# Splitting the weights on VectorE alone instead of on VectorE and GpSimd

### Which function is being tuned?

```python
def first_block(x, p, ...):          # two layers
    for i in range(DEPTH):
        h = rmsnorm(x, norm_mix[i])
        z = h @ w_in[i]
        ...
        y_a = nsa_mixer(...) @ w_up_nsa[i]
        y_b = retention(rq, rk, rv, rg) @ w_up_ret[i]
        mix = jax.nn.sigmoid(merge_a) * y_a + jax.nn.sigmoid(merge_b) * y_b
        x = x + mix @ w_out[i]
        h = rmsnorm(x, norm_mlp[i])
        x = x + jnp.square(jax.nn.relu(h @ w_ff1[i])) @ w_ff2[i]
        gate = jax.nn.sigmoid(rmsnorm(x, norm_ple[i]) @ w_ple_gate[i])
        x = x + gate * (p[i] @ w_ple[i])

def second_block(x, meta_tokens, ...):   # two layers, with 16 more tokens in front
    for layer in range(DEPTH):
        h = _rmsnorm(h_res, ln1_g[layer])
        proj = h @ w_in[layer]
        ...                              # three kinds of attention: out_a, out_b, out_c
        merged = (gates[:, :, 0] * (out_a @ wb_a.T)
                  + gates[:, :, 1] * (out_b @ wb_b.T)
                  + gates[:, :, 2] * (out_c @ wb_c.T))
        h_res = h_res + merged @ w_out[layer]
        h2 = _rmsnorm(h_res, ln2_g[layer])
        h_res = h_res + jnp.square(jax.nn.relu(h2 @ w_ff1[layer])) @ w_ff2[layer]
```

### Which lines change?

GpSimd's step of the split is taken out. VectorE's step covers all 1024 columns of a half, and one semaphore takes the place of the two that TensorE and the loads waited for. The position of the step in VectorE's order is as before.

```diff
-def lo_cut(u, half):
-
-    n = unit_columns(u) // 2
-    return half * n, half * n + n * TO_DVE // UNIT // 2 * 2, half * n + n
...
 def vector_program(nc, m, s, plan):
...
     def lo(u, half):
         slot = u % NSPL
-        begin, cut, _ = lo_cut(u, half)
+        n = unit_columns(u) // 2
+        cols = slice(half * n, half * n + n)
         yield from vec.wait_ge(s.hi_made, (u, half))
-        i = tt(m.lo[:, slot, begin:cut], m.raw[:, u % NRAW, begin:cut], m.hi[:, slot, begin:cut].bitcast(F32), ALU.subtract)
-        i.then_inc(*s.lo_made_v((u, half)))
+        i = tt(m.lo[:, slot, cols], m.raw[:, u % NRAW, cols], m.hi[:, slot, cols].bitcast(F32), ALU.subtract)
+        i.then_inc(*s.lo_made((u, half)))
...
 def gpsimd_program(nc, m, s, plan):
...
-    def lo(u, half):
-        slot = u % NSPL
-        _, cut, end = lo_cut(u, half)
-        yield from pool.wait_ge(s.hi_made, (u, half))
-        i = tt(m.lo[:, slot, cut:end], m.raw[:, u % NRAW, cut:end], m.hi[:, slot, cut:end].bitcast(F32), ALU.subtract)
-        i.then_inc(*s.lo_made_p((u, half)))
...
     def wait_weights(u, low):
         if low:
-            yield from pe.wait_ge(s.lo_made_v, (u, 1))
-            yield from pe.wait_ge(s.lo_made_p, (u, 1))
+            yield from pe.wait_ge(s.lo_made, (u, 1))
...
         if u >= NRAW:
-            yield from sp.wait_ge(s.lo_made_v, (u - NRAW, 1))
-            yield from sp.wait_ge(s.lo_made_p, (u - NRAW, 1))
+            yield from sp.wait_ge(s.lo_made, (u - NRAW, 1))
```

More of the change, by code:

```diff
@@ L40 @@
 N_UNITS = 2 * UNITS1 + 2 * UNITS2
-TO_DVE = 1152
 GB = (0, 1, 2)
@@ L229, in __init__ @@
         self.f_hi, self.cmp_s, self.logged = new("f_hi"), new("cmp_s"), new("logged")
-        self.lo_made_v, self.evac_v, self.sums_v, self.h_lo, self.x_done = map(
-            new, ("lo_made_v", "evac_v", "sums_v", "h_lo", "x_done"))
+        self.lo_made, self.evac_v, self.sums_v, self.h_lo, self.x_done = map(
+            new, ("lo_made", "evac_v", "sums_v", "h_lo", "x_done"))
         self.normed, self.maxed, self.factored, self.scaled_v, self.copied_v, self.act_lo_v = map(
@@ L236, in __init__ @@
         self.f_lo, self.turned_v, self.cmp_v, self.small_v = map(new, ("f_lo", "turned_v", "cmp_v", "small_v"))
-        self.lo_made_p, self.sums_p, self.squared_p, self.scaled_p, self.act_lo_p = map(
-            new, ("lo_made_p", "sums_p", "squared_p", "scaled_p", "act_lo_p"))
+        self.sums_p, self.squared_p, self.scaled_p, self.act_lo_p = map(new, ("sums_p", "squared_p", "scaled_p", "act_lo_p"))
         self.mixed, self.cmp_p, self.gains_p, self.roped_p, self.small_p = map(
@@ L2393, in rope_norm @@
         tt(v, v, m.rot2[rows, :, rope_first(layer, which, n):], ALU.add).then_inc(*s.roped_p((which, layer, n)))
-    do = {"lo": lo, "chunk": chunk, "start_meta": start_meta, "evac": evac, "z_sum": z_sum, "nsa_hidden": nsa_hidden,
+    do = {"chunk": chunk, "start_meta": start_meta, "evac": evac, "z_sum": z_sum, "nsa_hidden": nsa_hidden,
           "nsa_scores": nsa_scores, "nsa_apply": nsa_apply, "ret_gate": ret_gate, "mix": mix, "p_split": p_split,
```

### Where does the old version spend its time?

How to read it: one execution, slowest core, us unless ns; L and a number is a source line. 1 busy time by engine, 2 the same in 40 slices (tenths; PEclk the granted TensorE clock), 3 DMA queues, 4 the chain that set the end, 5 groups by cost and what they waited for, 6 DMA issues and landing times.

```text
span 2044.7 us, 37031 instructions
## 1 busy us (share of the span) xinstructions
PE 1929.5 (94%) x15282; PEld 1811.1 (89%) x15282; DVE 1232.2 (60%) x1794; ACT 980.8 (48%) x1696; POOL 1017.3 (50%) x872
## 2 busy tenths in 40 slices
PE   5999999998999999998999999899999999899999
PEld 5879899998879899997989878899999888789999
DVE  5466677657465677656465546677545654467753
ACT  3554544435454544435554556444335555554442
POOL 4344766655343766654432323666545233356663
PEclk9999999999999999999999999999999999899999
DMA  7423444544513454553422322345444223234453
GB/s 294 166 83 141 148 171 170 194 181 174 216 64 139 151 184 181 189 186 117 152 104 83 124 83 104 143 167 186 165 162 148 104 85 122 83 124 165 177 194 124
DMA packets 46087, 304.09 MB, mean 149 GB/s; under 512 B 6368, under 2 KB 9184, under 8 KB 9696
## 3 DMA queue, kind: packets, MB, share of 16 engines
q1 hardware_dynamic: 41792, 290.59, 39.3%
q10 hardware_dynamic: 4128, 11.14, 1.5%
HBM read 300.10 MB, written 1.05 MB: 147 GB/s over the span
## 4 chain that ended last, share of the span: by engine, by line
PE 63%; DVE 13%; issue 9%; ACT 8%; POOL 6%; ACTq 1%; DVEq 0%; POOLq 0%
PE ps L940 52%; DVE units_lo L1850 3%; ACT units_hi L1448 3%; POOL tmp L2306 2%; PE ps L1326 2%; POOL units_lo L2283 2%; ACT e L1589 1%; PE ps L1295 1%; DVE h_lo L1868 1%; DVE tmp L1920 1%; PE ps L1242 1%; POOL merge L2310 1%; ACT ff_hi L1515 1%; DVE small L2044 1%; PE ps L1267 1%
## 5 line engine op out<-in xcount | busy, mean ns | idle before, releaser
L2283 POOL TENSOR_TENSOR units_lo<-raw_units,units_hi 128x448 fp32r<-128x448 f32 (+2 forms) x548 | 741.2, 1369 | 480.1 <-ACT units_hi L1448 479.8
L1448 ACT ACTIVATE units_hi<-raw_units 128x1024 fp32r<-128x1024 f32 (+2 forms) x548 | 557.8, 1039 | 181.3 <-PE ps L940 147.4
L1850 DVE TENSOR_TENSOR units_lo<-raw_units,units_hi 128x576 fp32r<-128x576 f32 (+2 forms) x548 | 598.8, 1104 | 71.4 <-ACT units_hi L1448 70.8
L940 PE MATMUL ps<-h_hi,units_hi 128*128 128x256 f32 (+1 forms) x2512 | 390.6, 293 | 27.5 <-ACT units_hi L1448 20.1
L940 PE MATMUL ps<-h_hi,units_lo 128*128 128x256 f32 (+1 forms) x2512 | 375.7, 287 | 14.6 <-DVE units_lo L1850 7.7
L940 PE MATMUL ps<-h_lo,units_hi 128*128 128x256 f32 (+1 forms) x2512 | 369.3, 284 | 10.1 <-DVE h_lo L1868 9.0
L940 PEld LDWEIGHTS ps<-h_hi,units_hi 128*128 128x128 f32 x2512 | 335.7, 191 | 45.8 <-ACT units_hi L1448 20.1
L940 PEld LDWEIGHTS ps<-h_hi,units_lo 128*128 128x128 f32 x2512 | 332.9, 191 | 24.5 <-DVE units_lo L1850 15.6
L940 PEld LDWEIGHTS ps<-h_lo,units_hi 128*128 128x128 f32 x2512 | 329.7, 189 | 13.0 <-DVE h_lo L1868 11.0
L2306 POOL TENSOR_TENSOR tmp<-tmp 128x256 f32<-128x256 f32 (+1 forms) x128 | 101.8, 796 | 145.8 <-ACT ff_hi L1515 145.8
L1958 DVE TENSOR_TENSOR ff_lo<-tmp,ff_hi 128x256 fp32r<-128x256 f32 (+1 forms) x128 | 114.7, 896 | 80.8 <-POOL tmp L2306 80.7
(11 more groups left out here) (377 smaller groups left out, 2443.9 us busy)
## 6 DMA issues: line engine op xcount, KB each, us to landing
raw_units<-in_stream SPq DMA_DIRECT2D x274, 1024.0 KB, 4.8
w_k<-in_w ACTq DMA_DIRECT2D x4, 1024.0 KB, 6.7
w_v<-in_w ACTq DMA_DIRECT2D x4, 1024.0 KB, 14.1
consts<-in_consts SPq DMA_DIRECT2D x1, 1136.0 KB, 14.0
x_res<-in_x SPq DMA_DIRECT2D x1, 1024.0 KB, 6.0
out_x<-x_res SPq DMA_DIRECT2D x8, 128.0 KB, 5.2
consts<-in_consts ACTq DMA_DIRECT2D x1, 928.0 KB, 6.2
merge<-merge ACTq DMA_DIRECT2D x8, 68.2 KB, 2.1
```

The costliest lines, as they stand in the source:

```text
L940: i = matmul(out, stationary, moving, start=start and at == 0, stop=stop and at == len(passes) - 1, skip_group_check=True)
L1448: i = activation(m.hi[:, slot, cols], m.raw[:, u % NRAW, cols], ACT.Copy)
L1850: i = tt(m.lo[:, slot, begin:cut], m.raw[:, u % NRAW, begin:cut], m.hi[:, slot, begin:cut].bitcast(F32), ALU.subtract)
L2283: i = tt(m.lo[:, slot, cut:end], m.raw[:, u % NRAW, cut:end], m.hi[:, slot, cut:end].bitcast(F32), ALU.subtract)
```

### How fast was the old version?

| | before |
|---|---|
| time, median of three | 2040.15 us |
| profiled execution, time | 2046.05 us |
| profiled execution, span | 2044.7 us |
| TensorE matmul busy | 1929.5 us (94%) |
| VectorE busy | 1232.2 us (60%) |
| GpSimd busy | 1017.3 us (50%) |
| ScalarE busy | 980.8 us (48%) |
| TensorE's mean granted clock | 0.98 of full speed |

### What did the forecast say?

The prediction took TensorE, busy 94% of the span, to bound the kernel. Terms of 6.6 us (GpSimd's part), 8 us (mix's lower parts) and some 6 us (shorter chains) made about 20 us, to 2020 us, range 1998 to 2044 us.

### Faster or slower?

The edit saved 2.4% of the run time.

The changed kernel takes 1993.51 us (median, 1990.68 to 1993.62), the kernel before 2040.47 us beside it: a ratio of 0.9755, 95% interval 0.9731 to 0.9779. The two profiled executions, one of each kernel, differ by 55.4 us (span 2044.7 to 1989.3 us).

A forecast was written before the change was run, and what follows sets the result against it.

The forecast's parts named there:

- its cost on VectorE: VectorE's split of a half unit: 0.75 us undisturbed, 1.70 us disturbed for 576 columns; 1.20 us estimated for all 1024.
- 60 to 130 us of split: VectorE's work over 548 splits: 660 to 730 us forecast instead of 598.8 us, with VectorE under 65% busy.
- the 8.6 us of waits for VectorE's part: TensorE's waits for VectorE's part of the weights: 8.6 us before, forecast to stay about as they are.
- the direct wait for GpSimd's part: TensorE's waits for GpSimd's part of the weights: all 6.6 us forecast to go.
- The term for the mix's lower parts: TensorE's 15.5 us of waits for the mix's lower parts on GpSimd, whose queue also holds splits: 8 us forecast to go.
- The 6 us for shorter chains: Chains through GpSimd's squares, sums and gates: forecast to shorten and return some 6 us more, an estimate.
- The way to the other side: VectorE's in-order queue: work behind undisturbed splits 0.45 to 0.6 us later; at 50 places on TensorE's path, about 2060 us.
- the gain of 20 us: Whole kernel: the terms for TensorE's waits and GpSimd's chains together forecast about 20 us, 1%, less.

### Why was the prediction wrong in size and right in direction?

**The main cause.** GpSimd's piece of the split, its 448 of each 1024 columns of the weights' lower parts, blocked VectorE. With it, VectorE's 576 columns took 1104 ns in the mean, and 766 ns when GpSimd had no piece and VectorE's share was left at 576 columns (the lower parts of the other 448 were not made anew). In sum the split fell from 598.8 to 417.1 us, which alone is 182 us of VectorE's time; with the other operations that were held up, VectorE was busy for 1232.2 us with GpSimd's piece and for 940.5 us without it. So 448 columns on GpSimd cost VectorE 292 us, and VectorE itself needs 246 us to do them (1186.1 - 940.5). The sharing did not even relieve the engine that it was meant to relieve. In time: without GpSimd's piece and without added columns the kernel takes 1955.6 us, 88 us less than before; VectorE's added columns give 38 us back. These leave 50 us, where the change was measured at 47 us, since the kernel before took 2045.1 us beside that run and 2040.5 us beside the changed kernel. With GpSimd set to work on 352 columns that nobody waits for, the changed kernel's split went from 1227 to 1500 ns and its time to 2120.8 us.

**The blocking was seen, and its cost on VectorE was right.** The prediction read 0.75 us undisturbed and 1.70 us disturbed for VectorE's 576 columns from the timeline, and estimated 1.20 us for 1024 columns; the mean is 1.227 us. It said that VectorE would gain 60 to 130 us of split, and that its other operations would lose some waiting; the split grew by 68 us and the rest fell by 114 us, so that VectorE became less busy, not more.

The Trainium skill states this in SBUF — State Buffer, section "Who interferes with whom": a VectorE instruction with two inputs in SBUF contends with a GpSimd instruction that reads SBUF, one with at most one input there does not (outside the modes that use both of VectorE's ports), and the one that comes first keeps the other out. The traces agree: the lower part of the MLP's activations (ff_lo), both inputs in SBUF, went from 896 to 425 ns, while the residual's addition, with one input in PSUM, took 423 ns before and after.

**The step that failed: the 8.6 us of waits for VectorE's part "stay about as they are".** The prediction put this term of its sum at no change and gave no reason; the mean duration of VectorE's split does stay near the old one (1104 to 1227 ns). Beside it, it listed the direct wait for GpSimd's part, whose 6.6 us went as forecast. What set the time was how late VectorE's last split in a round, that is within one unit, came: in the first MLP product, ff_lo at 1.35 instead of 0.43 us and then a split at 1.70 instead of 0.75 us stood one behind the other in VectorE's order. In three of the four layers TensorE waited for the end of that chain at most units; in the third, where its own work on a unit is longer, it did not. Undisturbed, both together are 0.43 + 1.22 = 1.65 us instead of 3.05 us, even with all 1024 columns. The waits for VectorE's part fell from 8.6 to 2.0 us in the rows of the matmuls. In time it was more: with the change made for the units of this stretch alone the kernel took 2022.72 us, a ratio of 0.9899 (0.9878 to 0.9921), some 21 us less than before.

**The second half of that error: the row of the matmuls shows too little of a short wait.** In the first MLP product a unit took 6.10 us before and 5.63 us after, 0.47 us less, while the matmul rows showed a wait of 0.20 us per unit and the weight load rows 0.41 us. Over the whole kernel the matmul rows showed 8.6 us of waits for VectorE's part before the change and 2.0 us after, the weight load rows 22.5 and 3.0 us. In the first MLP product it was 6.1 us in the matmul rows and 13.6 us in the weight load rows, and the change made there alone shortened this stretch by 16.6 us. So the trace of before could have priced the term, but the prediction took it from the matmul rows. TensorE's busy time also fell, by 24.9 us (1929.5 to 1904.6) with the same 15282 matmuls. I estimate that some 10 us of this is the mean granted clock, which rose from 0.980 to 0.985 of full speed (0.020 x 2044.7 us less 0.015 x 1989.3 us). The rest fits waiting that the modelled ends of matmuls cover, which is not shown.

**The term for the mix's lower parts was nearly right.** Half of the 15.5 us that TensorE waited for the lower parts of the mix (the gated sum of the mixers' outputs) was expected to go; the waits fell by 6.4 us, to 9.1 us. The reason given was GpSimd's queue, and that is neither shown nor excluded: with GpSimd held at every split without any work the wait was 8.3 us and the kernel took 1992.35 us, the same as changed; with GpSimd working on columns that nobody waits for the wait was 15.2 us, but there VectorE was blocked too.

**The 6 us for shorter chains through GpSimd's squares, sums and gates is a term that no run shows.** The squares did not get shorter: their mean rose from 796 to 1019 ns.

**What stays open.** By the matmul rows and the run on the first MLP product alone, 6.6 + 6.4 + 21 = 34 of the 47 us have a place. The other 13 us were not traced to a wait; the granted clock may have a part in them. In the two profiled executions the stretches ahead of the MLP, too, became shorter: the mixers by 11.1 us, and the output product with the norm behind it by 11.3 us.

**The way to the other side had a price, but no more.** The prediction feared that longer splits would delay what stands behind them in VectorE's order, at 50 places by 0.45 to 0.6 us. (That is 22 to 30 us; its 2060 us for this case leaves out the gain of 20 us.) The 38 us by which the changed kernel is slower than the one in which VectorE makes no added columns (1993.5 against 1955.6 us) fit that in size, most of them in the mixers, around the output product and at the ple gate. Whether they come from VectorE's order or from its longer holds on GpSimd was not tried.

### What carries over to other kernels?

Before work on two-input operations is shared between VectorE and GpSimd, subtract what GpSimd's piece takes from VectorE: here 448 columns on GpSimd cost VectorE 292 us to save it 246 us. The sign is a wide spread of one operation of one shape, 0.75 to 1.70 us, with the long ones under a GpSimd operation. The Trainium skill, Perfetto Trace Analysis, section "Optimizing Scalar/DVE Operations", warns that offloading between these two might not help; here it cost 47 us. And where TensorE waits a little at every round, compare the length of a round, or sum the weight loads' waits (here 22.5 us), instead of the matmuls' (8.6 us).

### What did the hardware show that was not expected?

The blocking goes the other way too, and grew with the change: a square of 256 columns on GpSimd took 0.61 us with VectorE's split out of the way, and 1.41 us when a split of 1.22 us had begun 0.28 us before it, so that the mean rose from 796 to 1019 ns. Both from the kernel after, the second also shown above:

```profile
264.74 0.61 POOL L2291 TENSOR_TENSOR tmp<-tmp 128x256 f32<-128x256 f32 x1 [2.46 <-ACT ff_hi L1506]
...
266.38 1.41 POOL L2291 TENSOR_TENSOR tmp<-tmp 128x256 f32<-128x256 f32 x1 [1.03 <-ACT ff_hi L1506]
```

The first MLP product ran without waits at its units all the same.
